# Mixer order from a list scheduler: one list of blocks for each engine, the delta rule's steps ranked first

## What was changed

The tick list is replaced. A planner holds one block for each piece of work: its engine, a written duration, a rank, the blocks whose result it needs, the blocks that it must follow in its engine's list, and the banks or buffers that it takes and gives back. It walks through time: of the blocks that could start, it finds the earliest start, and among those of that engine that could start within 0.03 us of it takes the lowest rank. Delta steps have rank t - 1000, projections ranks from 0 up, so a delta step that could start now goes first. Each engine gets its own list. Banks and buffers are handed to the next user in that walk instead of in fixed rotation. Besides: the decay product takes its stationary operand by broadcast from the decay table, so that GpSimd no longer writes the replicated tile; the product that updates the state stands ahead of the output product, and the copy of the state ahead of the output's squares; a tile's output norm goes to another buffer; the delta rule's semaphores are doubled.

```diff
--- before.py
+++ after.py
@@ the order of before (removed) @@
-    def advance(aim, most, now):
-        left = most
-        for t in sorted(range(NT), key=lambda t: t / 4.0 + CHAIN * done[t] / DN_STEPS):
-            k = done[t]
-            if left == 0 or k == DN_STEPS or t / 4.0 + CHAIN * k / DN_STEPS >= aim:
-                continue
-            if group_at.get(t // GT, now) >= now or (k == GATE_STEP and gate_at.get(t, now) >= now):
-                continue
-            if (t >= NSET and done[t - NSET] < DN_STEPS) or (k == 19 and t > 0 and done[t - 1] <= 21) or not banks.step(t, k):
-                continue
-            tk.put(2, 0, ("dn", t, 0, k))
-            done[t] += 1
-            left -= 1
-            if k == DN_STEPS - 1:
-                ready.extend((now + 3, ("op", t, nh)) for nh in range(2))
...
-            advance(r - START + (n + 1.0) / n_tick if more else 99, 3, tk.now)
-            tk.now += 1
-    return tk.listed(), banks.use
@@ the order after (new) @@
+HOP = {"pe": 0.15, "act": 0.10, "dve": 0.11, "pool": 0.11, "sp": 0.1}
+TAIL = {"pe": 0.2, "act": 0.1, "dve": 0.085, "pool": 0.08, "sp": 0.0}
+LANDED = {"q": (50.5, 62.0, 73.0), "z": (84.0,), "sc": (92.0, 98.5, 108.5), "ada": (115.0, 122.0)}
+XLAND = [20.0, 21.0, 22.0, 23.0, 60.0, 62.0, 64.0, 66.0, 82.0, 84.0]
...
+    def start_of(self, key, free):
+        busy, rank, behind, listed, takes, gives, least, extra = self.blocks[key]
+        eng = key[0]
+        at = max(free[eng], least)
+        for b in behind:
+            at = max(at, self.end[b] + HOP[eng])
+        for what, user in takes:
+            if not self.spare[what]:
+                return None
+            at = max(at, min(self.spare[what])[0] + HOP[eng])
+        return at
+    def run(self):
+        free = {e: 0.0 for e in HOP}
+        waiting, follow = {}, {}
+        for key, b in self.blocks.items():
+            before = set(b[2]) | set(b[3])
+            waiting[key] = len(before)
+        could = {k for k, n in waiting.items() if n == 0}
+        while could:
+            starts = [(at, k) for k in could for at in [self.start_of(k, free)] if at is not None]
+            first, k0 = min(starts, key=lambda s: s[0])
+            eng = k0[0]
+            same = [(self.blocks[k][1], at, k) for at, k in starts if k[0] == eng and at <= first + 0.03]
+            rank, at, key = min(same)
+            busy, rank, behind, listed, takes, gives, least, extra = self.blocks[key]
+            for what, user in takes:
+                entry = min(self.spare[what])
+                self.spare[what].remove(entry)
+                self.held[(what, user)] = entry[1]
+                self.given[(what, user)] = (entry[1], entry[2])
+            free[eng] = at + busy
+            self.end[key] = at + busy + TAIL[eng] + extra
+            for what, user in gives:
+                self.spare[what].append((self.end[key], self.held.pop((what, user)), user))
+            self.listed[eng].append(key[1:])
+            could.remove(key)
+            for k in follow.get(key, []):
+                waiting[k] -= 1
+                if waiting[k] == 0:
+                    could.add(k)
...
+def plan():
...
+        for c in range(12):
+            i = 12 * g + c
+            ring, pre, acc = ("ring", ("q", i, 0)), ("pre", ("q", i)), ("acc", ("q", i))
+            gate = [("pe", "dn", 4 * (g - 2) + 3, 0, "o")] if g >= 2 else []
+            P.add("pe", ("q", i, 0, 0), 0.855, i, behind=turned_in(g), listed=prior("pe", "q", i, 0, 1) + gate, takes=[ring], least=LANDED["q"][c // 4] if g == 0 else 0.0)
+            P.add("pe", ("q", i, 0, 1), 0.855, i - 0.5, listed=[("pe", "q", i, 0, 0)])
+            P.add("act", ("q", i, 0, 2), 1.17, i, behind=[("pe", "q", i, 0, 1)], listed=prior("act", "q", i, 0, 2), takes=[pre, acc], gives=[ring])
+            P.add("pool", ("q", i, 0, 3), 0.3, i, behind=[("act", "q", i, 0, 2)], listed=[("pool", "q", i, 0, 2)])
+            P.add("dve", ("q", i, 0, 3), 0.67, i, behind=[("act", "q", i, 0, 2), ("pool", "q", i, 0, 2)], listed=prior("dve", "q", i, 0, 3))
+            P.add("act", ("q", i, 0, 6), 0.53, i - 0.3, behind=[("dve", "q", i, 0, 5)], listed=prior("act", "q", i, 0, 6))
+            old = (last_of(g - 2, "o", "pe") + last_of(g - 2, "r", "dve")) if g >= 2 and c == 0 else []
+            P.add("dve", ("q", i, 0, 7), 0.6, i - 0.4, behind=[("act", "q", i, 0, 6), ("pool", "q", i, 0, 3)] + old, listed=prior("dve", "q", i, 0, 7), gives=[pre, acc])
...
+            P.add("pe", ("z", i, 0, 0), 0.855, u, behind=turned_in(g), listed=prior("pe", "z", i, 0, 1) + old, takes=[ring], least=LANDED["z"][0] if g == 0 else 0.0)
...
+            P.add("pe", ("op", t, nh, 0), 0.855, u, behind=[("act", "dn", t, 0, "oc"), ("dve", "op", 0, 0, 0)] + [("dve", "sc", t // 4 * 4 + c, 2, 2) for c in range(4)], listed=order, takes=ring)
+            P.add("pe", ("op", t, nh, 1), 0.855, u - 0.5, listed=[("pe", "op", t, nh, 0)])
...
+            P.add(eng, key[1:], busy, t - 1000, behind=[(e, "dn", t, 0, x) for e, x in behind], listed=chain + list(listed), takes=at[0], gives=at[1])
...
+        dn("pe", "gr", 0.86, listed=[("pe", "dn", t - NSET, 0, "o")] if t >= NSET else [], takes=["gr"])
+        also(("pe", "dn", t, 0, "gr"), [("pool", "gb", g, 0, 5)])
+        dn("act", "egr", 0.5, [("pe", "gr")])
+        dn("pe", "tr", 0.45)
+        also(("pe", "dn", t, 0, "tr"), [("dve", "q", 12 * g + 11, 0, 7)])
+        dn("dve", "kdec", 0.6, [("pe", "tr")])
+        also(("dve", "dn", t, 0, "kdec"), [("act", "gb", g, 0, 6)])
+        dn("dve", "vtok", 0.6)
+        dn("pe", "mk", 0.22, [("act", "egr")])
+        dn("act", "DT", 1.1, [("pe", "mk")], gives=["gr"])
+        dn("pe", "kk", 0.23, takes=["kk"])
+        dn("dve", "BT", 0.6, [("pe", "kk"), ("act", "DT")], gives=["kk"])
+        dn("pool", "dg", 0.7, [("dve", "BT")])
+        dn("pe", "qk", 0.23, takes=["qk"])
+        dn("dve", "att", 0.6, [("pe", "qk")], gives=["qk"])
+        dn("dve", "W0", 0.36, [("pool", "dg")])
+        dn("pe", "x0", 0.23, [("dve", "W0")], [("pe", "dn", t - NSET, 0, "tro")] if t >= NSET else [], takes=["x0"])
+        dn("act", "X0", 0.5, [("pe", "x0")], gives=["x0"])
+        for k in range(1, 7):
+            dn("pe", "y%d" % k, 0.2, [("act", "X%d" % (k - 1))], takes=["y%d" % k])
+            dn("dve", "Y%d" % k, 0.33 if k > 1 else 0.6, [("pe", "y%d" % k)], gives=["y%d" % k])
+            if k == 1:
+                dn("dve", "qke", 0.62, [("act", "egr"), ("pe", "qk")])
+            else:
+                dn("pool", "id%d" % k, 0.38, [("pe", "w%d" % (k - 1))])
+            if k < 6:
+                dn("pe", "x%d" % k, 0.2, [("dve", "Y%d" % k)] + ([("act", "W%d" % (k - 1))] if k > 1 else []), takes=["x%d" % k])
+                dn("act", "X%d" % k, 0.28, [("pe", "x%d" % k)], gives=["x%d" % k])
+            dn("pe", "w%d" % k, 0.2, [("dve", "Y%d" % k)] + ([("pool", "id%d" % k), ("act", "W%d" % (k - 1))] if k > 1 else []), takes=["w%d" % k])
+            dn("act", "W%d" % k, 0.28, [("pe", "w%d" % k)], gives=["w%d" % k])
+        dn("pe", "s1", 0.23, [("dve", "qke")], takes=["s1"])
+        dn("dve", "r", 0.6, [("pe", "s1"), ("dve", "vtok")], gives=["s1"])
+        dn("pe", "pr", 0.23, [("dve", "r"), ("act", "W6")], takes=["pr"])
+        dn("act", "vn", 0.5, [("pe", "pr")], gives=["pr"])
+        dn("pe", "s3", 0.23, [("act", "vn"), ("dve", "kdec")], takes=["s3"])
+        dn("pe", "o", 0.46, [("act", "vn"), ("dve", "att")], takes=["o"])
+        dn("dve", "S", 1.05, [("pe", "s3")], gives=["s3"])
+        dn("act", "Sb", 0.52, [("dve", "S")])
+        dn("act", "sq", 1.85, [("pe", "o")])
+        dn("dve", "ov", 0.08, [("act", "sq")])
+        dn("pool", "pw", 1.2, [("dve", "ov")])
+        dn("dve", "on", 0.6, [("pool", "pw")], gives=["o"])
+        dn("dve", "onz", 0.35, [("dve", "on")])
+        also(("dve", "dn", t, 0, "onz"), [("dve", "z", t, 0, 3)])
+        dn("pe", "tro", 0.24, [("dve", "onz")])
+        dn("act", "oc", 0.48, [("pe", "tro")])
+        if t:
+            also(("pe", "dn", t, 0, "s1"), [("act", "dn", t - 1, 0, "Sb")])
...
@@ banks, buffers and semaphores @@
                 self.Y = self.vn = gb[:, 512:1024]
+                self.on = self.X
                 self.egr = self.r = AA.alloc(1024)
                 self.DT = self.W = AA.alloc(1024)
-                self.BT = self.on = AA.alloc(1024)
+                self.BT = AA.alloc(1024)
...
-        d_pe = [sem("d_pe%d" % i) for i in range(NSET)]
...
+        d_pe = [sem("d_pe%d" % i) for i in range(2 * NSET)]
...
             def fill(kind, idx, part):
-                n = RING[(kind, idx, part)]
-                if n - 3 < 4:
+                b, user = RING[(kind, idx, part)]
+                if user is None:
                     pe_at.wait_ge(ada_dve, ada_after[3])
-                    return pbanks[n % 3]
-                was, j, at = RING_USER[n - 3]
+                    return pbanks[b]
...
@@ TensorE @@
-                    if step == 1:
```

(144 more changed lines are left out.)

540 lines of the change are left out of this document (243 added, 297 removed).

## What the kernel has to compute

```python
def layer(x, c):                       # x (8, 2048, 1024) float32, one layer
    sh_m, sc_m, g_m, sh_f, sc_f, g_f = split(silu(c) @ w_ada + b_ada, 6)
    h = rmsnorm(x, pre_mix_norm_w) * (1 + sc_m) + sh_m
    x = x + g_m * rmsnorm(token_mixer(h), post_mix_norm_w)
    h = rmsnorm(x, pre_ffn_norm_w) * (1 + sc_f) + sh_f
    y = square(relu(h @ w_ff1)) @ w_ff2            # d_ff 4096
    return x + g_f * rmsnorm(y, post_ffn_norm_w)

def token_mixer(h):
    qkv, z, a, b, s_b, s_c, s_h = split(h @ w_in)  # qkv 1536 columns, z, s_b, s_c, s_h 512 each
    q, k, v = heads(silu(causal_conv4(qkv)))       # 4 heads of 128
    q, k = l2norm(q), l2norm(k)
    g, beta = -exp(a_log) * softplus(a + dt_bias), sigmoid(b)
    # delta rule: S_t = exp(g_t) (I - beta_t k_t k_t^T) S_(t-1) + beta_t k_t v_t^T ; o_t = S_t^T q_t
    o = gated_delta_rule_chunked(q, k, v, g, beta)
    o_dn = rmsnorm(o, dn_norm_w) * silu(z)
    y_sc = s_b * causal_conv3(s_c * s_h)
    return concat(o_dn, y_sc) @ w_out
```

## Baseline

| what | value |
| --- | --- |
| time, median of 3 | 1066.98 us (1066.81 to 1068.2) |
| profiled execution, its time | 1066.94 us |
| its span, slowest core (core 2) | 1065.4 us |
| spans of the cores | 1058.3 to 1065.4 us |
| TensorE busy | 879.3 us, 83% |
| VectorE busy | 570.6 us, 54% |
| ScalarE busy | 480.4 us, 45% |
| GpSimd busy | 216.7 us, 20% |

### One profiled run, no edit

One profiled execution on the slowest core, in us unless ns is written; L12 is line 12 of the kernel. 1 busy time (PEld: TensorE's weight loads), 2 busy tenths in 40 slices (PEclk: granted clock), 3 DMA queues, 4 the chain that ended last, 5 costly groups with the idle time before them and its releaser, 6 DMA issues.

```text
span 1065.4 us, 20430 instructions; the slowest of 8 cores (1058.3 to 1065.4 us)
## 1 busy us (share of the span) xinstructions
PE 879.3 (83%) x6785; PEld 544.5 (51%) x6880; DVE 570.6 (54%) x1030; ACT 480.4 (45%) x1116; POOL 216.7 (20%) x481
## 2 busy tenths in 40 slices
PE   0475787777868877789768999999999999999996
PEld 0332354443434444344444666666666666666663
DVE  1176797666977787776665434335253435344322
ACT  2377576645776555654565233242323232332411
POOL 5133234322232123333322000000010000000000
PEclk9986898888998999899989999999999999999998
DMA  8999673643010030235920951102020202010001
GB/s 171 162 209 167 99 131 49 80 77 64 21 48 13 2 40 9 34 41 73 158 49 13 177 88 35 47 2 80 1 80 1 80 1 80 1 56 25 20 21 40
DMA packets 42246, 67.83 MB, mean 64 GB/s; under 512 B 4000, under 2 KB 29728, under 8 KB 42144
## 3 DMA queue, kind: packets, MB, share of 16 engines
q0 software_dynamic: 32352, 38.82, 26.2%
q1 hardware_dynamic: 9792, 27.70, 8.5%
HBM read 96.93 MB, written 8.39 MB: 99 GB/s over the span
## 4 chain that ended last, share of the span: by engine, by line
PE 58%; issue 12%; DVE 11%; ACT 9%; DMA 6%; POOL 3%; DVEq 1%; another core or an unknown queue 0%; ACTq 0%; POOLq 0%
PE pb L1003 21%; PE pb L1022 16%; PE pb L841 9%; DMA arena<-w_in 4%; PE pb L853 3%; DVE arena L1307 3%; ACT arena L1042 2%; DMA arena<-w_out 2%; ACT arena L1039 2%; DVE arena L1412 1%; PE pb L891 1%; PE pb L944 1%; ACT arena L1086 1%; PE ptb L785 1%; POOL arena L1481 1%
## 5 line engine op out<-in xcount | busy, mean ns | idle before, releaser
L841 PE MATMUL pb<-arena 128*128 128x512 bf16 x848 | 235.4, 407 | 11.9 <-DMA arena<-w_in 5.7
L1003 PE MATMUL pb<-arena 128*128 128x256 bf16 x2048 | 228.6, 273 | 1.8 <-DVE arena L1356 1.8
L1022 PE MATMUL pb<-arena 128*128 128x512 bf16 x992 | 221.6, 379 | 1.7
L1003 PEld LDWEIGHTS pb<-arena 128*128 128x128 bf16 x2048 | 200.3, 98 | 31.8 <-issue 2.2
L1192 ACT ACTIVATE arena<-pb 128x512 f32<-128x512 f32 x128 | 76.4, 597 | 256.4 <-PE pb L1003 239.1
L1436 DVE TENSOR_TENSOR arena<-arena 128x512 bf16<-128x512 f32 x128 | 87.3, 691 | 173.6 <-ACT arena L1192 173.6
L1022 PEld LDWEIGHTS pb<-arena 128*128 128x128 bf16 x1024 | 99.6, 98 | 110.9
L841 PEld LDWEIGHTS pb<-arena 128*128 128x128 bf16 x896 | 82.2, 103 | 89.4 <-issue 35.6
L1307 DVE SCALAR_TENSOR_TENSOR arena<-arena 128x512 f32<-128x512 f32 x144 | 109.4, 770 | 32.0 <-ACT arena L1086 27.7
L1479 POOL TENSOR_SCALAR arena<-arena 128x1 f32<-128x1 f32 x64 | 14.4, 225 | 467.4 <-DVE arena L1444 191.5
L853 PE MATMUL pb<-arena 128*128 128x512 bf16 x241 | 66.4, 406 | 6.0 <-DVE arena L1352 5.1
(11 more groups left out here) (171 smaller groups left out, 1183.1 us busy)
## 6 DMA issues: line engine op xcount, KB each, us to landing
arena<-x SPq DMA_DIRECT2D x32, 512.0 KB, 5.2
arena<-w_ff POOLq DMA_DIRECT2D x16, 1024.0 KB, 21.5
arena<-w_ada POOLq DMA_DIRECT2D x12, 1024.0 KB, 15.7
out<-arena SPq DMA_DIRECT2D x16, 512.0 KB, 2.9
arena<-w_in POOLq DMA_DIRECT2D x7, 1024.0 KB, 73.2
arena<-w_out POOLq DMA_DIRECT2D x2, 1024.0 KB, 14.0
arena<-b_ada SPq DMA_DIRECT2D x4, 256.0 KB, 8.1
arena<-w_post SPq DMA_DIRECT2D x2, 256.0 KB, 13.1
```

The source lines that it names most:

```text
L841: i = pe.matmul(ps, lhsT=lhsT, rhs=rhs, start=(kc == 0), stop=(kc == 7))
L1003: i = pe.matmul(pbanks[n % 2][:, j * 256:(j + 1) * 256], lhsT=w[:, kc, c0:c0 + 128], rhs=yT[:, kc, g * 256:(g + 1) * 256], start=(kc == 0) ...
L1022: i = pe.matmul(pbanks[2 + 2 * t + nh], lhsT=hidT[b % 2][:, f, t * 128:(t + 1) * 128], rhs=ff2_s[:, fc, nh * 512:(nh + 1) * 512], start=(f ...
```

## On the chip

The edit saved 8.7% of the run time.

The changed kernel takes 975.04 us (median of 4 runs, 972.43 to 976.06) against 1067.59 us before; the ratio is 0.9126, 95% interval 0.9103 to 0.915. The profiled core has a span of 974.5 us against 1065.4.

The account below looks back on a forecast made before the run. The prediction took TensorE as the mixer's busiest engine, 337 of 426 us from 107 to 533 us, with 89 us idle. Its sum was 1067 - 45 - 5 + 8 = 1025 us, range 1000 to 1058.

Parts of the forecast that it names:

- TensorE stands at a delta step whose operand isn't there yet: Mixer, 107 to 533 us: idle lies before small delta products, 32.2 us before w products, 17.6 before the chain's first.
- Half of the 89 idle microseconds come back, about 45: Mixer, 107 to 533 us: projection halves of about 0.86 us placed in TensorE's gaps return about 45 of 89 us.
- the time from 53 to 107 us: Mixer before 107 us: little can move, as weights arrive at DMA share 1.14 and TensorE is busy 14.21 of 27 us.
- Denser work holds the clock up, 5 us: TensorE in the mixer: denser work should hold the clock up, gaining some 5 us.
- In-order lists with wrong durations and a busier VectorE cost 8 us: Mixer: real latencies differ from the written ones and VectorE becomes co-critical, costing some 8 us.
- near 300 us: VectorE's load from 107 to 533 us before the change: not the bound, but not far behind TensorE.
- The state's path gets shorter: Delta rule's state path: it loses the four squares ahead of the state's copy; no size given.
- The way to a slower end: Delta steps first starve projections early, bunch VectorE and ScalarE load, and in-order lists stall: about 1080 us; slower 0.12.

## Afterwards

### Why the prediction found the place and missed half of the size

**The main cause.** The mixer got shorter by 91 us because TensorE stands idle less in it, and because it needs less busy time for the same products, at a higher granted clock. Against a kernel that has the old order and the same products, idle time ahead of the MLP fell from 156.8 to 90.0 us and busy time from 440.2 to 411.0 us. What makes the difference is the order of the lists and the banks that go with it, not the instructions: with the decay product by broadcast, the state's product ahead of the output's and the state's copy ahead of the squares, but in the old tick order, the kernel took 1072.2 us, 5 us more than the old kernel beside it. The same holds beyond the single profiled core. In each profile six of the eight cores have all their matmul records; their medians up to the start of the MLP are

| kernel | time, us | TensorE idle, us | TensorE busy, us |
| --- | --- | --- | --- |
| old order | 1067.6 | 159.3 | 429.1 |
| old order, new instructions | 1072.2 | 159.5 | 435.5 |
| planned, mean durations and level rank | 1049.9 | 141.0 | 434.0 |
| planned, mean durations | 1020.3 | 127.4 | 415.8 |
| planned, level rank | 1012.9 | 117.1 | 420.9 |
| planned, fixed rotation | 1000.3 | 106.0 | 416.4 |
| the change | 975.0 | 90.5 | 406.8 |

Each planned variant loses more to the change in idle time (51, 37, 27 and 16 us) than in busy time (27, 9, 14 and 10 us).

Inside the new order three things carry it, each taken away by itself. With every written duration replaced by its engine's mean it took 1020.29 us instead of 975, with the delta steps ranked level with the projections 1012.88 us, with the projection banks and convolution buffers in fixed rotation 1000.33 us. Their single losses of 45, 38 and 25 us add to 108, more than the whole gain of 92, so they partly overlap. Durations and rank together lost 75 us (1049.92 us).

**"TensorE stands at a delta step whose operand isn't there yet": right about the place, half right about the reason.** The place: in front of all the delta rule's products together TensorE was idle 81.7 us up to the MLP in the old order and 21.7 us in the new one, 60 of the 74 us that came back. In the old order TensorE, which takes its list in order, stood 29.3 us before the w products from 107 to 480 us; in the new one 2.7 us, in the same stretch. The old order's row in the groups of instructions (busy us, mean ns, idle before them), 107 to 480 us:

```profile
L944 PE MATMUL pb<-arena 128*128 128x64 bf16 x280 | 20.1, 195 | 29.3 <-ACT arena L1165 14.7 <-DVE arena L1379 7.0 <-DVE arena L1420 3.3
```

The Trainium skill (PSUM — Partial Sum Buffer, section Engine vs sequencer instructions) states that matmuls start and complete in program order, so one early delta step holds up every projection behind it; the 29.3 us agree with this.

The reason: most of these waits are not for an operand. The operands of a w product (the last product of a doubling step) come from VectorE (L1390, L1392), from ScalarE's copy of the w before it (L1167) and from GpSimd (L1597). The row names others, here from 107 us to the MLP at 592 us:

```profile
L944 PE MATMUL pb<-arena 128*128 128x64 bf16 x384 | 27.4, 195 | 34.1 <-ACT arena L1165 16.7 <-DVE arena L1379 8.5 <-DVE arena L1420 3.3
```

L1165 copies an x product out of its PSUM bank, L1379 reads the product of keys and queries out of its own, L1420 the output. None of them writes what a w product reads; they set free one of the delta rule's three banks, and in the old list 14 of the 96 w products take a bank that an x product of another tile held before, 11 one that a product of keys and queries held, and 4 one that an output held. So 28.5 of the 34.1 us were waits for a bank that another tile still held, which the forecast took for waits for an operand. Only the wait before the first product of the chain (19.7 us from 107 us to the MLP, on L1385, which writes its operand) is as it said. The change gives out these three banks by its planned times too, and it lists the x and the w product of a doubling step as blocks of their own, where the old list had them side by side. Every planned kernel that was run has both, so their share is not measured; with mean durations and level rank they are part of what leaves 17 us.

**"Half of the 89 idle microseconds come back, about 45": the step that failed, mis-sized.** The half was a guess without a row. 74 us came back between the profiled cores of before and after, 69 us by the medians above: 24 to 29 us more than forecast, the largest part of the miss. One reason is the share: from 107 us to the MLP 65 of 103.6 idle us went, 63% and not half. The second is the stretch counted: the forecast counted idle time up to 533 us only (89 us) and took the mixer to end at some 560 us, but the MLP's first product starts at 592.4 us in the old kernel. The third is the time from 53 to 107 us, of which the forecast said that little could move because weights still arrive (DMA share 1.12): its idle time fell from 19.9 to 10.5 us at the same DMA share of 1.11, and the first delta product starts at 93.1 instead of 104.9 us. A full DMA queue there didn't mean that TensorE had nothing it could do.

**"Denser work holds the clock up, 5 us": right in kind, mis-sized.** The granted clock rose from 0.75 to 0.94 from 53 to 107 us, and from 0.92 to 0.94 from there to the MLP. Busy time fell by 17 us between the profiled cores, by 22 us between the medians, and by 29 us against the new instructions in the old order, where the clock was 0.90 from 107 us on and the projections' mean matmul was 413 ns instead of 394. The Trainium skill (TensorE: Matmul & The Clock Gate, section Part 1: The HAM clock gate) states that the array runs at 1.2 GHz or 2.4 GHz by how busy it has been; the figures between the two levels are means over a stretch, and in the two stretches from 53 us on the order with less idle time shows the higher mean. Not every row agrees: from 0 to 53 us TensorE is busy only 12.3 of 53 us, and the clock reads 1.00. That the denser order is what raised the clock is therefore argued and not shown. What speaks for it is that the four planned kernels with more idle time (106 to 141 us) all have the longer busy time too (416 to 434 us against 407), with the same products; the two do not rise in step.

With the two measured terms the sum is 1067 - 74 - 17 = 976 us, where 975 was measured. It must close, as the MLP did not change and the two terms are the whole shift of its start. Against the forecast's 45 + 5 - 8 = 42 us, the idle time gave 29 us more, the busy time 12 us more, and the 8 us of cost did not come.

**"In-order lists with wrong durations and a busier VectorE cost 8 us": not seen.** From 107 us to the MLP VectorE is busy 325.2 of 394 us, 83%, where it was 344.3 of 485, 71%; TensorE waits for it still, but for 9.3 us at most at one place. (VectorE's load from 107 to 533 us in the old kernel, "near 300 us" in the forecast, is 312.4 us.) The risk of wrong durations is real and larger than priced: with every duration replaced by its engine's mean 45 us were lost. The written ones are close enough for the gain that was measured.

**"The state's path gets shorter": true and worth nothing.** With the four squares back ahead of the state's copy, in the new order, the kernel took 971.71 us against 975.04, with intervals of the ratio that overlap. The forecast had put no number on it, rightly as it turned out.

**The way to a slower end** was that delta steps first would starve the projections. The opposite holds here: with the delta steps ranked level with the projections the kernel is 38 us slower. A reading of this that no run tests by itself: a delta step is short and sets off work on three other engines, and a projection half is at hand behind it.

Left open: how the 17 us that remain with mean durations and level rank divide between the walk over dependencies, the free banks (the delta rule's own among them), the separate blocks for x and w, the other buffer for the output norm and the doubled semaphores; which side edit costs the 5 us in the old order, where the idle time is the same and the busy time is longer; and whether the banks' 25 us come from shorter waits for a bank or from the other order that the planner makes with them.

### What to carry to other kernels

Where an in-order engine is 79% busy (381.4 of 485 us) and its idle time lies before small dependent steps while large independent ones stand behind them, most of that idle time can come back (here 65 of 104 us): count it from the first to the last instruction that the order touches, and allow for a higher clock. Look at who ends each wait: if it is not a writer of an operand, it is a bank or a buffer that comes free. Order the lists with each block's own duration, put the steps of the long chain first, and give banks to whoever comes next; each of these was worth 25 to 45 us here. The share of weight loads rose with it: they fill 208.7 of 394 us (53%) in the mixer after, 213.2 of 485 (44%) before. (The Trainium skill, Perfetto Trace Analysis, section Identifying Performance Opportunities, gives the load share as a better measure than matmul busy time, since matmuls are pipelined. Here both rose together, the matmul busy share from 79% to 90%.) The MLP's load share, 305.8 of 473 us (65%), is no mark for the mixer: its first layer has matmuls of 256 columns, with 200.3 us of loads for 228.6 us busy, the mixer's projections have 512, with 81.4 us of loads for 229.0 us busy.

### What the runs showed of the hardware that was not expected

With the same products on TensorE the order and the banks changed its busy time by 29 us, 7% (440.2 to 411.0 us), along with the granted clock (0.89 as the mean up to the MLP in the old order, 0.95 in the new one). And taking the replicated decay tile off GpSimd, an engine that mostly waits, gave nothing that can be seen in the old order: the kernel with this and the two swaps was 0.5% slower.
